# A two-layer decoder trunk: the expert rows of u and v gathered in alternation, one slot of work per unit

**Trace summary.** The page is one execution under the profiler, slowest core; times in us unless marked ns, Lnnn a source line. Parts: engine busy times, 40 slices in busy tenths (PEclk is TensorE's granted clock), DMA queues, the critical chain, the costliest instruction groups (busy, mean ns, idle before and its releaser), DMA issues.

```text
span 3462.3 us, 34059 instructions
## 1 busy us (share of the span) xinstructions
PE 2792.6 (81%) x8772; PEld 1492.9 (43%) x8772; DVE 2317.9 (67%) x5525; ACT 732.3 (21%) x2044; POOL 1939.9 (56%) x2079
## 2 busy tenths in 40 slices
PE   8968988989888888787877977888888667666675
PEld 6634444445444444344433544444444333333332
DVE  2356676676675777687777577678777666676665
ACT  2322222221232221221123122122213101111011
POOL 0035656556555566566655556566665666666665
PEclk9989999999998989898988989999899888888887
DMA  5379999999998999999999899999998999999998
GB/s 150 109 268 353 341 347 379 337 349 347 338 376 317 344 364 355 368 373 358 345 366 365 299 349 364 369 358 369 362 355 309 376 357 350 358 370 371 367 348 327
DMA packets 411009, 1177.70 MB, mean 340 GB/s; under 512 B 36656, under 2 KB 139056, under 8 KB 410928
## 3 DMA queue, kind: packets, MB, share of 16 engines
q0 software_dynamic: 294912, 1073.87, 82.4%
q1 hardware_dynamic: 116016, 102.85, 9.6%
HBM read 1172.38 MB, written 4.19 MB: 340 GB/s over the span
## 4 chain that ended last, share of the span: by engine, by line
PE 39%; issue 17%; DVE 16%; DMA 14%; POOL 10%; ACT 3%; POOLq 1%; DVEq 0%; ACTq 0%; SPq 0%
PE acc L897 24%; DMA u_ring<-in_peer_u,expert 13%; DVE u_ring L1244 10%; POOL v_ring L450 7%; PE qk_bank L726 5%; POOL u_ring L450 3%; PE vo_bank L733 2%; DVE h L1253 1%; PE z_bank L777 1%; PE vo_bank L796 1%; ACT diag L601 1%; DVE h L1112 1%; ACT L596 1%; PE t_bank L745 1%; PE vo_bank L745 0%
## 5 line engine op out<-in xcount | busy, mean ns | idle before, releaser
L897 PE MATMUL acc<-v_ring,diag 128*128 128x512 f32 x4076 | 1927.9, 631 | 487.8 <-ACT diag L601 487.8
L1244 DVE CUSTOM_DVE_ANT_0 u_ring<-u_ring,x_cur 128x1024 f32<-128x1024 f32 x1024 | 1220.3, 1218 | 703.6 <-DMA u_ring<-in_peer_u,expert 683.9
L450 POOL DMA_INDIRECT v_ring<-in_peer_v,expert x1024 | 976.6, 954 | 949.6 <-PE acc L897 749.2
L897 PEld LDWEIGHTS acc<-v_ring,diag 128*128 128x128 f32 x4076 | 809.2, 203 | 1489.6 <-issue 1097.4
L450 POOL DMA_INDIRECT u_ring<-in_peer_u,expert x1024 | 960.1, 938 | 561.7 <-issue 484.8
L601 ACT ACTIVATE diag<-ident,coef 128x128 f32<-128x128 f32 x1024 | 306.0, 387 | 69.0 <-DVE coef L1278 69.0
L726 PE MATMUL qk_bank<-peer_xT,w_pq 128*128 128x256 f32 x1024 | 226.7, 379 | 2.7 <-ACT peer_xT L477 2.7
L726 PEld LDWEIGHTS qk_bank<-peer_xT,w_pq 128*128 128x128 f32 x1024 | 192.0, 190 | 28.9 <-ACT peer_xT L477 4.1
L596 ACT ACTIVATE gelu_exp<-g 128x16 f32<-128x16 f32 x64 | 13.8, 216 | 539.7 <-DVE g L1271 539.4
L509 ACT ACTIVATE attnT<-t_bank 128x128 f32<-128x128 f32 (+2 forms) x48 | 21.7, 452 | 323.4 <-PE t_bank L786 323.3
L1121 DVE TENSOR_TENSOR_SCAN work<-work 128x128 f32<-128x128 f32 (+1 forms) x64 | 52.8, 825 | 52.7 <-ACT work L504 51.9
(11 more groups left out here) (175 smaller groups left out, 2327.9 us busy)
## 6 DMA issues: line engine op xcount, KB each, us to landing
w_pq<-in_peer_w_query SPq DMA_DIRECT2D x32, 1024.0 KB, 16.5
u_ring<-in_peer_u,expert POOLq DMA_INDIRECT x1024, 6.6
v_ring<-in_peer_v,expert POOLq DMA_INDIRECT x1024, 6.5
w_queries<-in_sb_w_qkv SPq DMA_DIRECT2D x16, 512.0 KB, 8.2
w_k<-in_sb_w_qkv SPq DMA_DIRECT2D x16, 512.0 KB, 9.5
w_v<-in_sb_w_qkv SPq DMA_DIRECT2D x16, 512.0 KB, 8.7
wo<-in_sb_w_o SPq DMA_DIRECT2D x16, 512.0 KB, 5.4
w_queries<-in_sw_w_qkv SPq DMA_DIRECT2D x4, 2048.0 KB, 33.2
```

What stands on the lines that cost most here:

```text
L450: pool.indirect_dma_start(ring[:, k % SLOTS, :], None, table.rearrange("l e d -> (l e) d"), bass.IndirectOffsetOnAxis(ap=expert[:, t, k:k ...
L897: ins = pe.matmul(acc[c][:], diag[:, k, :], v_ring[:, k % SLOTS, c * BANK:(c + 1) * BANK], start=(k == 0), stop=(k == rows - 1), skip_grou ...
L1244: dve.tensor_tensor_reduce(row, row, x_cur[:], 1.0, 0.0, ALU.mult, ALU.add, hid[:, k:k + 1]).then_inc(u_slots_free, 1)
```

**Timings so far.**

| | before |
|---|---|
| time, median of 3 runs | 3466.76 us (3465.16 to 3467.21) |
| span of the profiled execution | 3462.3 us |
| TensorE busy | 2792.6 us (81%) |
| VectorE busy | 2317.9 us (67%) |
| GpSimd busy | 1939.9 us (56%) |
| ScalarE busy | 732.3 us (21%) |
| DMA, mean over the span | 1177.70 MB, 340 GB/s |
| queue of the gathers, share of 16 DMA engines | 82.4% |

**Reference program.**

```python
def peer(x, w_query, sub_keys, expert_u, expert_v):
    q = (xt @ w_query).reshape(T, PEER_HEADS, 2, PEER_HALF)
    sc = jnp.einsum('thpc,hpnc->thpn', q, sub_keys).astype(jnp.float32)
    top_s, top_i = lax.top_k(sc, PEER_TOPK)
    cand = top_s[:, :, 0, :, None] + top_s[:, :, 1, None, :]
    cand_s, cand_i = lax.top_k(cand.reshape(T, PEER_HEADS, PEER_TOPK * PEER_TOPK), PEER_TOPK)
    ...
    expert = i1 * PEER_KEYS + i2
    gate = jax.nn.softmax(cand_s, axis=-1)
    # for each chunk of tokens:
        h = jnp.einsum('cd,chkd->chk', xc, expert_u[ec])
        coef = (gc * jax.nn.gelu(h.astype(jnp.float32))).astype(xc.dtype)
        return jnp.einsum('chk,chkd->cd', coef, expert_v[ec])
...
for i in range(DEPTH):
    h = h + (stick_breaking_attention if i % 2 == 0 else sliding_window_attention)(rmsnorm(h, ...), ...)
    h = h + peer(rmsnorm(h, ffn_norm[i]), ...)
```

**Change tried.** GpSimd's order becomes u(n,0), v(n-1,0), u(n,1), v(n-1,1) and so on: the v gathers of a unit run one unit behind its u gathers, and both rings are fed in turn. Every engine's program is unrolled into one slot for each of the 64 units; slot n holds the products of unit n, the matmuls of unit n-1 and the choice of the experts of unit n+1, cut into pieces. Each attention pair is done in a slot of its own (slots 2, 3, 5, 6, 8, 9, 11 and 12 of a stage), with pieces of the unit's matmuls between its steps, where before a pair was spread over two units. The queries and scores of the next head are computed in the even slots. Some small tiles get a second buffer (`gate`, `hid`, four of `expert`). For the last unit, VectorE no longer adds the last five v rows. In the diff, loads, semaphore arithmetic and the removed bodies of the loops are left out.

```diff
-LAST_ROWS = 11
+ALL_UNITS = STAGES * UNITS
+HEADS = STAGES * PEER_HEADS
+PAIR_SLOTS = [2, 3, 5, 6, 8, 9, 11, 12]
+NORM_SLOT = 1
+TURN_SLOT = 13
...
+def tile_of(n):
+    return first_tile(n // UNITS) + n % NT
+def pair_in(n):
+    s, j = divmod(n, UNITS)
+    return PAIR_SLOTS.index(j) if s + 1 < STAGES and j in PAIR_SLOTS else None
+def head_in(n):
+    s, j = divmod(n, UNITS)
+    head = PEER_HEADS * s + j // 2 + 1
+    return head if j % 2 == 0 and head < HEADS else None
...
-            for s in range(STAGES):
-                with pool.Fori(0, PEER_HEADS) as hd:
-                    for t in range(NT):
-                        first = UNITS * s + t
-                        pool.wait_ge(expert_ready, hd * NT + (first + 1))
-                        pool.sem_inc(gather_turn, 1)
-                        for table, ring, landed, free in ((peer_u, u_ring, u_landed, u_slots_free),
-                                                          (peer_v, v_ring, v_landed, v_slots_free)):
-                            for k in range(TOPK):
-                                pool.wait_ge(free, hd * (NT * TOPK) + (first * TOPK + k + 1))
-                                pool.sem_inc(gather_turn, 1)
-                                pool.indirect_dma_start(
-                                    ring[:, k % SLOTS, :], None, table.rearrange("l e d -> (l e) d"),
-                                    bass.IndirectOffsetOnAxis(ap=expert[:, t, k:k + 1], axis=0),
-                                    element_offset=(s // 2) * KEYS * KEYS * D).then_inc(landed[k % SLOTS], 16)
+            def gather(table, ring, slot, rows, n, landed):
+                pool.indirect_dma_start(
+                    ring[:, slot, :], None, table.rearrange("l e d -> (l e) d"),
+                    bass.IndirectOffsetOnAxis(ap=rows, axis=0),
+                    element_offset=(n // UNITS // 2) * KEYS * KEYS * D).then_inc(landed[slot], 16)
+            for n in range(ALL_UNITS + 1):
+                m = n - 1
+                for k in range(TOPK):
+                    if n < ALL_UNITS:
+                        if k == 0:
+                            pool.wait_ge(expert_ready, n + 1)
+                        pool.wait_ge(u_slots_free, TOPK * n + k + 1)
+                        gather(peer_u, u_ring, k % SLOTS, expert[:, n % 4, k:k + 1], n, u_landed)
+                    if m >= 0:
+                        pool.wait_ge(v_slots_free, TOPK * m + k + 1)
+                        gather(peer_v, v_ring, k % SLOTS, expert[:, m % 4, k:k + 1], m, v_landed)
...
+            def unit_gelu(n):
+                act.wait_ge(gelu_arg_ready, n + 1)
                 act.activation(gelu_exp[:], g3[:], ACT.Exp).then_inc(gelu_exp_ready, 1)
-                act.wait_ge(coef_ready, n)
-                act.wait_ge(v_slots_free, hd * (NT * TOPK) + ((UNITS * s + t) * TOPK + SLOTS))
+            def unit_diag(n):
+                act.wait_ge(coef_ready, n + 1)
+                act.wait_ge(v_slots_free, TOPK * n + SLOTS)
                 for k in range(TOPK):
                     act.activation(diag[:, k, :], ident[:], ACT.Copy, scale=coef[:, k:k + 1]).then_inc(diag_ready, 1)
...
+            for n in range(ALL_UNITS):
+                s, j = divmod(n, UNITS)
                 p = s + 1
+                i, head = pair_in(n), head_in(n)
+                if n >= 1:
+                    unit_diag(n - 1)
+                if p < STAGES and s and j == NORM_SLOT:
+                    act.wait_ge(acc_added, UNITS * s)
                     norm_roots(2 * s + 2, p)
                     norm_copies(2 * s + 2, attn_xT)
+                if p < STAGES and j == TURN_SLOT:
+                    norm_roots(2 * p + 1, p)
+                    norm_copies(2 * p + 1, peer_xT)
+                if i is not None and p == 1:
+                    copy_qk0(p, i)
+                    copy_v0(p, i)
+                    gates0(p, i, 0)
+                elif i is not None:
+                    copy_proj1(p, i)
+                if head is not None:
+                    copy_scores(head)
+                if i is not None and p == 1:
+                    gates0(p, i, 1)
+                    copy_attnT0(p, i, 0)
+                    gates0(p, i, 2)
+                    copy_attnT0(p, i, 1)
+                    gates0(p, i, 3)
+                    copy_o0(p, i, 0)
+                    copy_attnT0(p, i, 2)
+                elif i is not None:
+                    root1(p, i)
+                    copy_headT1(p, i)
+                    exp1(p, i, 0)
+                    exp1(p, i, 1)
+                    copy_outputs1(p, i)
+                if n + 1 < ALL_UNITS:
+                    unit_gate(n + 1)
+                if i is not None and p == 1:
+                    copy_attnT0(p, i, 3)
+                    copy_o0(p, i, 1)
+                unit_gelu(n)
+            unit_diag(ALL_UNITS - 1)
...
+            def slot(n):
+                s, j = divmod(n, UNITS)
                 p = s + 1
+                i, head = pair_in(n), head_in(n)
+                before = pair_in(n - 1) if j else None
+                m = n - 1
+                def v_rows(k0, k1):
+                    if m >= 0:
+                        unit(m, k0, k1)
+                if before is not None:
+                    pe.wait_ge(h_added, NT * (PAIRS * p + before) + 1 + CREDIT)
+                if p < STAGES and s and j == NORM_SLOT + 1:
                     pe.wait_ge(xT_ready, 2 * NT * (2 * s + 3))
+                if p < STAGES and j == TURN_SLOT + 1:
+                    pe.wait_ge(xT_ready, 2 * NT * (2 * p + 2))
+                v_rows(0, 2)
+                if before is not None:
+                    pe.wait_ge(h_added, NT * (PAIRS * p + before) + 2 + CREDIT)
+                if i is None:
+                    v_rows(2, 4)
+                    if head is not None:
+                        score_head(head)
+                        pe.wait_ge(scores_ready, head + 1)
+                    v_rows(4, 6)
+                    if p < STAGES and (s and j == NORM_SLOT or j == TURN_SLOT):
+                        if j == NORM_SLOT:
+                            norm(2 * s + 2, p)
+                        else:
+                            norm(2 * p + 1, p)
+                    v_rows(6, TOPK)
+                elif p == 1:
+                    project_q0(p, i)
+                    project_k0(p, i)
+                    project_v0(p, i)
+                    v_rows(2, 6)
+                    z0(p, i, 0)
+                    if head is not None:
+                        score_head(head)
+                    z0(p, i, 1)
+                    v_rows(6, 8)
+                    transpose0(p, i, 0)
+                    z0(p, i, 2)
+                    if head is not None:
+                        pe.wait_ge(scores_ready, head + 1)
+                    apply0(p, i, 0)
+                    transpose0(p, i, 1)
+                    z0(p, i, 3)
+                    apply0(p, i, 1)
+                    v_rows(8, 10)
+                    transpose0(p, i, 2)
+                    apply0(p, i, 2)
+                    v_rows(10, 12)
+                    transpose0(p, i, 3)
+                    apply0(p, i, 3)
+                    v_rows(12, 14)
+                    output(p, i, 0, [z_own[:], t_own[:]])
+                    output(p, i, 1, [qk_bank[:], vo_bank[:]])
+                    v_rows(14, TOPK)
+                else:
+                    project1(p, i)
+                    v_rows(2, 6)
+                    if head is not None:
+                        pe.wait_ge(q_copied, i + (PAIRS * (p % 2) + 1))
+                        score_head(head)
+                    transpose_heads1(p, i)
+                    v_rows(6, 8)
+                    z1(p, i, 0)
+                    z1(p, i, 1)
+                    v_rows(8, 10)
+                    transpose1(p, i, 0)
+                    if head is not None:
+                        pe.wait_ge(scores_ready, head + 1)
+                    apply1(p, i, 0)
+                    transpose1(p, i, 1)
+                    v_rows(10, 12)
+                    apply1(p, i, 1)
+                    v_rows(12, 14)
+                    output(p, i, 0, [z_own[:], t_own[:]])
+                    output(p, i, 1, [qk_bank[:], vo_bank[:]])
+                    v_rows(14, TOPK)
+            for n in range(ALL_UNITS):
+                slot(n)
+            unit(ALL_UNITS - 1, 0, TOPK)
...
+            def slot(n):
+                s, j = divmod(n, UNITS)
                 p = s + 1
+                i = pair_in(n)
+                before = pair_in(n - 1) if j else None
+                more = n + 1 < ALL_UNITS
+                products(n, 0, 1)
+                if n >= 1:
+                    coefficients(n - 1)
+                if before is not None:
+                    add_output(p, before, 0, [z_own[:], t_own[:]])
+                if n >= 2:
+                    add_unit(n - 2)
+                if before is not None:
```

(204 more changed lines are left out.)

513 lines of the change are left out of this document (101 added, 412 removed).

**Estimate beforehand.** Gathers set the pace in the PEER stages, with DMA not always full; in pair slots TensorE limits. Savings of 88 + 98 less 48 us of bubbles, about 140 us, gave 3325 us, range 3215 to 3440 with 8 chances in 10.

**Outcome.** New time over old: 0.9605, so faster.

| | before | after |
|---|---|---|
| time, median | 3466.99 us (3465.16 to 3469.63) | 3330.88 us (3324.78 to 3336.48) |
| ratio to before | | 0.9605, 95% interval 0.9591 to 0.9619 |
| span of the profiled execution | 3462.3 us | 3332.2 us |
| mean granted TensorE clock (share of 2.4 GHz) | 0.895 | 0.953 |

A forecast was written before the change was run, and what follows sets the result against it.

The forecast's parts named there:

- the order of the gathers: PEER stages: alternating the rings lets VectorE and TensorE work at once, lifting DMA from 305 GB/s in v gathers.
- stages 1 and 2: Pair slots take about 50 us of TensorE, others 43 us of DMA: 746 us against 795, 49 us saved each.
- A stage-3 unit at 43 us: Stage 3: 17.6 MB a unit at 412 GB/s takes about 43 us, not 48.5; 88 us saved over 16 units.
- Stage 0 wins nothing: Stage 0: pair slots about 61 us of TensorE, others 43 us of DMA, summing to 832 us against 835.
- Two us of bubble in a pair slot: All 24 pair slots: TensorE waits in order for VectorE and ScalarE, 2 us each, 48 us lost.
- The rival of the forecast: Pair slots: TensorE stalls hold v, then u gathers; at 10 us a slot about 3515 us; slower given 0.10.
- The tail "as it is": Kernel's end: the 16 last v rows after the last u stay about as they are.

**Why the forecast was right in sum and wrong in its stages.**

**Main cause, as forecast: the order of the gathers.** Before the change, GpSimd issued a unit's 16 v gathers after its 16 u gathers, and the later v gathers waited each for a TensorE row of 1.72 us: DMA ran at 305 GB/s in a window of 5 us there and at 415 GB/s in one while u gathers ran. With u and v gathers in turn, both rings drain at once; DMA held 403 GB/s over the first 15 units of stage 3, which fell from 715.0 to 647.4 us, 47.7 to 43.2 us a unit. With half of TensorE's v work left out the old order takes 43.95 us a unit there and the changed kernel 43.14 us, so the gap of 4.5 us closes to 0.8 us: it hangs on the row's cost. The new slots are no gain by themselves: with blocks of u and v gathers put back into them the kernel took 4650.64 us. What the alternation would be worth in the old layout wasn't tried.

**The total, 3325 us forecast, 3330.88 us measured.** The terms behind it missed by more than the total, in both directions: stage 0 came out 65 us better than forecast, the other terms together 76 us worse. That they nearly cancel is luck.

| term | forecast | measured |
|---|---|---|
| stage 0 | -3 us, and 16 us of new bubbles | -52.0 us |
| stages 1 and 2 | -49 us each, and 16 us of new bubbles each | -7.0 and -17.9 us |
| stage 3 | -88 us (16 units) | -67.6 us (15 units) |
| last unit to the end | as before | +7.9 us |
| start | not priced | +6.5 us |

**A stage-3 unit at 43 us: right.** Measured 43.2 us. The saving was too high because the unit before was taken as 48.5 us, from a count of gathers in a 300 us window; the starts of the units give 47.7 us, and the sixteenth unit is the tail and gained nothing. The method of the price (bytes of a unit over the rate that DMA shows when nothing holds it) was sound.

**"Stage 0 wins nothing": wrong.** The forecast charged each pair slot 61 us of TensorE and the other slots 32.8 us of it, from busy time in the old layout. In the stage's pair slots TensorE was busy 50.5 us on average, in the others 37.9 us: some of a pair's work runs into the next slot (slot 4, which has no pair, takes 52.1 us), and one slot of each kind comes to 88.4 us of TensorE, not 93.8. Pair slots took 54.2 us, the others 45.2 us against 43 forecast. TensorE's busy time in the stage fell from 737.7 to 707.4 us and its idle time from 109.9 to 88.2 us. Of the 30 us of busy time some 17 are 35 matmuls fewer (2332 records against 2367, at 0.48 us each before): v rows now run one unit late, and this work comes back in stage 3 and the last unit. The rest fell at a granted clock of 0.96 against 0.91. In the old stage 3 the clock is seen to fall while TensorE has nothing to do (windows of 5 us, then TensorE's first matmuls after it):

```profile
3090.00:3095.00 5.00, 0.00 (x0) 0.00 (x0) 5.00 (x9) 0.00 (x0) 3.75 (x4) 0.50 1.02 407
3095.00:3100.00 5.00, 0.69 (x1) 0.50 (x2) 4.50 (x19) 1.36 (x5) 3.75 (x4) 0.50 1.03 410
...
3099.31 11.11 PE L897 MATMUL acc<-v_ring,diag 128*128 128x512 f32 x20 [17.35 <-ACT diag L601]
```

A grant of 0.50 is 1.2 GHz. The forecast used busy time at that mix of clocks as a fixed price. That the clock is what shortened the rest of the busy time in stage 0 isn't shown: in stage 1 the same 2067 matmuls took 677.8 us at 0.93 and 666.4 us at 0.90 before.

**Two us of bubble in a pair slot: wrong for stages 1 and 2, and the largest miss toward the slow side.** TensorE stood idle for 10.7 us in a pair slot of stages 1 and 2 (3.7 us in stage 0). Pair slots took 55.8 and 54.8 us against 50.3 forecast without bubbles; they grew by less than the idle time, as here too part of the pair's work ran into the next slot. The forecast also took each of these stages as 795 us before, from the rate of gathers in shorter windows; they took 812 us, which hid 17 us of the miss in each. The cause is the order of steps on engines that take them strictly in turn, shown by two moves: with the root of the head sums ahead of the score copies on ScalarE the kernel took 3290.16 us, and with the head norm also earlier on VectorE 3250.67 us, 80 us under the changed kernel. Stages 1 and 2 then took 759.3 and 758.3 us, where the forecast with its 2 us bubbles had 762. The Trainium skill, "PSUM — Partial Sum Buffer", section "Engine vs sequencer instructions", says that ScalarE's and VectorE's queues are strictly first in, first out; the 15.01 us for which VectorE waited behind a 0.30 us root agrees.

**The rival of the forecast, a single gather stream that passes TensorE's stalls on to VectorE at 10 us a pair slot and makes the kernel slower: half right.** A stall of that size was there, 10.7 us in 16 of the 24 pair slots, but not from the stream, and not enough to undo the gain. In the eight pair slots of stage 1 VectorE waited for no u row and TensorE for no v row; VectorE's 48.9 us of waits for u rows all lie in the other slots (in stage 2 it is 1.3 us in the pair slots and 49.3 us in the others). With the v gathers four rows further behind, its waits for u rows in stage 1 fell to 11.9 us and the kernel got slower, 3391.72 us, as VectorE then waited longer for the last v row of each unit. The old layout had idle time of its own there, 145 us of TensorE in stage 1 before (811.9 less 666.4) and 127 us after (804.9 less 677.8), so a new stall of 85 us over eight slots mostly took the place of an old one.

**The tail "as it is": wrong by 7.9 us.** Before, VectorE added the last five v rows while TensorE did eleven. Now TensorE does all 16 after the last coefficients, in one run of matmuls (the kernel before, then the changed one):

```profile
3434.63 20.99 PE L897 MATMUL acc<-v_ring,diag 128*128 128x512 f32 x44 [18.80 <-ACT diag L601]
...
3300.03 27.73 PE L852 MATMUL acc<-v_ring,diag 128*128 128x512 f32 x64 [1.38 <-ACT diag L584]
```

The last unit takes 76.0 us against 68.1, and 6.7 us of the difference is this run of matmuls. The effect of that removal alone wasn't tried.

**Why unchanged parts didn't limit it.** In the changed stage 3, slots in which the next head's weights are loaded (about 1.2 MB more) take 44 to 47 us and the others 41 to 43, with the same 32 gathers. GpSimd's 32 x 1.24 us, 39.7 us, is below both. So DMA, and not GpSimd's issue, is the limit. The Trainium skill, "Trainium Kernel Development and Optimization", section "Key Constraints", says that DMAs of all queues share the same 16 engines; the alternation of long and short slots agrees.

**What to carry to other kernels.**

If two rings are drained by two engines and one queue fills them, fill them in turn and a unit apart, and price the unit at its bytes over the rate of a window in which nothing holds the gathers. But the layout must then have both engines' work ready at once: the same slots with blocked gathers were 34% slower than the kernel before. When many small steps of a chain are put into one slot, look for a long wait on a short instruction (15.01 us on 0.30 us): here it marked an in-order queue, and moving one step was worth 41 us.

**What the runs showed of the hardware that wasn't expected.**

The stage-3 rate of 403 GB/s over 647 us on one core, with a DMA share of 1.02, is what these 4 KB row gathers can reach beside 1 MB loads. With half of TensorE's v work left out of the changed kernel, its mean granted clock was 0.79 instead of 0.953, and 0.70 in stage 3, so part of the rows there ran at 1.2 GHz; it cost nothing (43.14 us a unit against 43.16), since DMA was the limit. And moving v gathers four rows later, a change of order alone with every engine's program untouched but GpSimd's, cost 61 us: VectorE's waits for the last v row of a unit rose from 34.0 to 98.2 us in stage 1.
